# Stick-breaking attention weights in log space: a suffix sum by triangular products on TensorE instead of a multiplicative scan on VectorE

### What is the reference?

```python
def stick_breaking(q, k, v):            # per block of 128 queries t, over keys s
    z = jnp.einsum('bqhd,bshd->bhqs', q[:, t0:t1], k[:, :t1]) * scale
    strict = s_idx[None, :] < t_idx[:, None]
    log_keep = jnp.where(strict, jax.nn.log_sigmoid(-z), 0.0)
    suffix = lax.cumsum(log_keep, axis=3, reverse=True) - log_keep
    A = jnp.where(strict, jnp.exp(jax.nn.log_sigmoid(z) + suffix), 0.0)
    out = jnp.einsum('bhqs,bshd->bqhd', A, v[:, :t1])
```

### Which lines change?

The scores are computed with keys on the partitions (`triangle(pa, k_b, q_b)`), so nothing is turned round later. ScalarE copies the scaled scores to `z` and makes softplus from Abs, Exp and Ln, with VectorE's maximum and addition. GpSimd masks `sp`, VectorE splits it into `sp_hi` and `sp_lo`, and TensorE sums it over keys with products against a triangle and a matrix of ones: 12 fp32r matmuls of 512, 384 or 256 columns and four fp32 matmuls of 128 columns, in place of ten transposes. VectorE subtracts the sum from `z`, GpSimd masks the result, and ScalarE takes its exponential.

```diff
+        tri_r = sb("tri_r", [P, P], F32R)
...
             for h in range(HEADS):
...
                 gp.wait_ge(S["silu_done"], h + 1)
                 gp.dma_start(k_a[0:DQK_A, :], silu[DQK_A:P, :]).then_inc(S["ka_landed"], 16)
-                gp.wait_ge(S["z_sb"], 2 * h + 2)
-                for buf, fill, name in ((keep, 1.0, "keep_masked"), (beta, 0.0, "beta_masked")):
-                    for i in range(TB):
-                        d = buf[:, LOW[i] + P * i:LOW[i] + P * (i + 1)]
-                        gp.affine_select(out=d, in_=d, compare_op=ALU.is_gt, fill=fill, base=0,
-                                         pattern=[[-1, P]], channel_multiplier=1).then_inc(S[name], 1)
+                gp.wait_ge(S["sp_done"], h + 1)
+                for i in range(TB):
+                    d = sp[:, TRI[i]:TRI[i] + P]
+                    gp.affine_select(out=d, in_=d, compare_op=ALU.is_gt, fill=0.0, base=0,
+                                     pattern=[[1, P]], channel_multiplier=-1).then_inc(S["sp_masked"], 1)
...
+                gp.wait_ge(S["arg_b_done"], h + 1)
+                for i in range(TB):
+                    d = z[:, TRI[i]:TRI[i] + P]
+                    gp.affine_select(out=d, in_=d, compare_op=ALU.is_gt, fill=NEG, base=0,
+                                     pattern=[[1, P]], channel_multiplier=-1).then_inc(S["arg_b_masked"], 1)
...
                 a.wait_ge(S["z_made"], h + 1)
                 a.wait_ge(S["rows_stored"], 16)
-                a.activation(beta[:, :], pa[:, 0:TRI_COLS], ACT.Sigmoid, scale=HD_B ** -0.5).then_inc(S["z_sb"], 1)
+                a.activation(z[:, :], pa[:, 0:TRI_COLS], ACT.Copy, scale=HD_B ** -0.5).then_inc(S["z_sb"], 1)
+                a.wait_ge(S["z_sb"], h + 1)
                 a.wait_ge(S["conv"], 4 * h + 4)
-                a.activation(keep[:, :], pa[:, 0:TRI_COLS], ACT.Sigmoid, scale=-HD_B ** -0.5).then_inc(S["z_sb"], 1)
+                a.activation(sp[:, :], z[:, :], ACT.Abs).then_inc(S["sp_act"], 1)
+                a.wait_ge(S["sp_act"], 3 * h + 1)
+                a.activation(sp[:, :], sp[:, :], ACT.Exp, scale=-1.0).then_inc(S["sp_act"], 1)
                 a.wait_ge(S["tile_made"], n + 5)
                 a.activation(v_aT[:, :], proj[:, 0], ACT.Copy).then_inc(S["tile_free"], 1)
+                a.wait_ge(S["sp_act"], 3 * h + 2)
+                a.activation(sp[:, :], sp[:, :], ACT.Ln, bias=1.0).then_inc(S["sp_act"], 1)
 
                 a.activation(silu[:, :], conv[:, :], ACT.Sigmoid).then_inc(S["silu_sig"], 1)
...
-                a.wait_ge(S["a_turned_b"], h + 1)
-                a.activation(aT[:, :], pa[:, 0:TRI_COLS], ACT.Copy).then_inc(S["a_b"], 1)
+                a.wait_ge(S["arg_b_masked"], 4 * h + 4)
+                a.activation(z[:, :], z[:, :], ACT.Exp).then_inc(S["a_b"], 1)
 
                 a.wait_ge(S["num_made"], h + 1)
...
+                v.wait_ge(S["sp_act"], 3 * h + 3)
+                v.scalar_tensor_tensor(sp[:, :], z[:, :], 0.0, sp[:, :], ALU.max, ALU.add).then_inc(S["sp_done"], 1)
                 v.wait_ge(S["silu_sig"], h + 1)
                 v.tensor_tensor(silu[:, :], silu[:, :], conv[:, :], ALU.mult).then_inc(S["silu_done"], 1)
-                v.wait_ge(S["keep_masked"], 4 * h + 4)
-                for i in (3, 2, 1, 0):
-                    n = P * (i + 1)
-                    x, o = keep[:, LOW[i]:LOW[i] + n], kept[:, LOW[i]:LOW[i] + n]
-                    v.tensor_tensor_scan(o[:, ::-1], x[:, ::-1], ones[:, 0:1].broadcast_to([P, n]), 1.0, ALU.mult, ALU.mult)\
-                        .then_inc(S["kept"], 1)
-                v.wait_ge(S["beta_masked"], 4 * h + 4)
-                v.wait_ge(S["kept"], 4 * h + 4)
-                v.tensor_tensor(beta[:, 0:TRI_COLS - 1], beta[:, 0:TRI_COLS - 1], kept[:, 1:TRI_COLS], ALU.mult)\
-                    .then_inc(S["a_done"], 1)
+                v.wait_ge(S["sp_masked"], 4 * h + 4)
+                v.tensor_copy(sp_hi[:, :], sp[:, :]).then_inc(S["sp_hi"], 1)
+                v.wait_ge(S["sp_hi"], h + 1)
+                v.tensor_tensor(sp_lo[:, :], sp[:, :], sp_hi[:, :], ALU.subtract).then_inc(S["sp_lo"], 1)
                 split_lo(ga + 2, 1, 1)
...
+                v.wait_ge(S["c_made"], h + 1)
+                v.tensor_tensor(z[:, :], z[:, :], pa[:, 0:TRI_COLS], ALU.subtract).then_inc(S["arg_b_done"], 1)
 
                 v.wait_ge(S["num_sq"], 4 * h + 4)
...
                 t_.wait_ge(S["qk_normed"], 2 * h + 2)
-                for i in range(TB):
-                    mm = t_.matmul(pa[:, LOW[i]:LOW[i] + P * (i + 1)], q_b[:, P * i:P * (i + 1)], k_b[:, 0:P * (i + 1)],
-                                   start=True, stop=True)
-                mm.then_inc(S["z_made"], 1)
+                triangle(pa, k_b, q_b).then_inc(S["z_made"], 1)
...
-                t_.wait_ge(S["a_done"], h + 1)
+                t_.wait_ge(S["sp_lo"], h + 1)
                 t_.wait_ge(S["v_sb"], 2 * h + 2)
-                for j in range(TB):
-                    for i in range(j, TB):
-                        o = TRI[j] + P * (i - j)
-                        mm = t_.transpose(pa[:, o:o + P], beta[:, LOW[i] + P * j:LOW[i] + P * (j + 1)], ident[:, :])
-                mm.then_inc(S["a_turned_b"], 1)
+                for i in range(TB):
+                    mms = [(tri_r if i2 == i else ones_r, i2, s_) for i2 in range(i, TB - 1) for s_ in (sp_hi, sp_lo)]
+
+                    mms.append((tri if i == TB - 1 else ones, TB - 1, sp))
+                    for q, (w, i2, s_) in enumerate(mms):
+                        mm = t_.matmul(pa[:, TRI[i] + P * (i2 - i):TRI[i] + SEQ - P * i], w[:, :],
+                                       s_[:, TRI[i2]:TRI[i2] + SEQ - P * i2], start=(q == 0), stop=(q == len(mms) - 1))
+                mm.then_inc(S["c_made"], 1)
...
-                weighted(pa[:, 0:512], lambda i: v_b[:, P * i:P * (i + 1)], aT).then_inc(S["pv_b_made"], 1)
+                weighted(pa[:, 0:512], lambda i: v_b[:, P * i:P * (i + 1)], z).then_inc(S["pv_b_made"], 1)
```

More of the change, by code:

```diff
@@ L127, in program @@
         y_lo = at("y_lo", 16 * K, [P, KT, SEQ], F32R)
-        kept = at("kept", 37 * K, [P, TRI_COLS])
+        sp_hi = at("sp_hi", 32 * K, [P, TRI_COLS], F32R)
+        sp_lo = at("sp_lo", 37 * K, [P, TRI_COLS], F32R)
         sq_hi = at("sq_hi", 32 * K, [P, 2, SEQ], F32R)
         sq_lo = at("sq_lo", 36 * K, [P, 2, SEQ], F32R)
-        beta = at("beta", 42 * K, [P, TRI_COLS])
-        keep = at("keep", 47 * K, [P, TRI_COLS])
-        aT = at("aT", 47 * K, [P, TRI_COLS])
+        z = at("z", 42 * K, [P, TRI_COLS])
+        sp = at("sp", 47 * K, [P, TRI_COLS])
         decay = at("decay", 52 * K, [P, TRI_COLS])
@@ L141, in program @@
         qk_pad = at("qk_pad", 47 * K, [P, 3 + SEQ])
+        tri = at("tri", 89.25 * K, [P, P])
         col = sb("col", [P, TB])
@@ L396, in _ @@
             gp.tensor_copy(ones_r[:, :], ones[:, :]).then_inc(S["consts"], 1)
+            gp.affine_select(out=tri[:, :], in_=ones[:, :], compare_op=ALU.is_ge, fill=0.0, base=0,
+                             pattern=[[-1, P]], channel_multiplier=1).then_inc(S["consts"], 1)
+            gp.affine_select(out=tri_r[:, :], in_=ones[:, :], compare_op=ALU.is_ge, fill=0.0, base=0,
+                             pattern=[[-1, P]], channel_multiplier=1).then_inc(S["consts"], 1)
             gp.wait_ge(S["rows_ready"], 1)
@@ L418, in _ @@
                                      pattern=[[1, P]], channel_multiplier=-1).then_inc(S["p_masked"], 1)
+                gp.wait_ge(S["arg_b_done"], h + 1)
[3 more added lines that the diff above has]
+                                     pattern=[[1, P]], channel_multiplier=-1).then_inc(S["arg_b_masked"], 1)
             x_tiles = x_in.rearrange("(t p) d -> p t d", p=P)
-            gp.wait_ge(S["a_done"], HEADS)
+            gp.wait_ge(S["c_made"], HEADS)
             for t in (0, 1):
@@ L883, in _ @@
             split_lo(1, 1, 1)
-            v.wait_ge(S["consts"], 7)
+            v.wait_ge(S["consts"], 9)
             v.wait_ge(S["rows_act"], 3)
@@ L1323, in _ @@
             mm.then_inc(S["tile_made"], 2)
-            t_.wait_ge(S["consts"], 7)
+            t_.wait_ge(S["consts"], 9)
             def gate_rows():
@@ L1376, in head @@
                 t_.wait_ge(S["tile_free"], n + 5)
-                t_.wait_ge(S["z_sb"], 2 * h + 2)
+                t_.wait_ge(S["z_sb"], h + 1)
                 for m, vT in enumerate((v_bT, v_aT)):
```

### What does the profiler show before the change?

One profiled execution on the slowest core, in us unless ns is written; L12 is line 12 of the kernel. 1 busy time (PEld: TensorE's weight loads), 2 busy tenths in 40 slices (PEclk: granted clock), 3 DMA queues, 4 the chain that ended last, 5 costly groups with the idle time before them and its releaser, 6 DMA issues.

```text
span 1273.0 us, 15937 instructions
## 1 busy us (share of the span) xinstructions
PE 1247.4 (98%) x5864; PEld 1008.9 (79%) x5864; DVE 686.8 (54%) x1171; ACT 609.2 (48%) x902; POOL 67.4 (5%) x152
## 2 busy tenths in 40 slices
PE   6999999999999999999999999999999999999998
PEld 5787887888788888788888888887877777677787
DVE  6545445444635545543342443444368989666671
ACT  5745555554555563441331322435366655656820
POOL 1101010110101020000000000000000000000000
PEclk9999999999999999999999999999999999999999
DMA  6323222232222234123131222223213233534611
GB/s 216 113 75 102 75 71 74 70 111 74 82 74 91 74 114 154 37 100 132 66 132 66 99 99 99 96 106 142 85 67 108 100 109 133 206 125 156 257 67 66
DMA packets 26488, 134.38 MB, mean 106 GB/s; under 512 B 3320, under 2 KB 4408, under 8 KB 13648
## 3 DMA queue, kind: packets, MB, share of 16 engines
q1 hardware_dynamic: 16992, 107.49, 24.4%
q0 software_dynamic: 4848, 16.92, 4.0%
q10 hardware_dynamic: 4608, 9.44, 2.0%
HBM read 121.23 MB, written 11.55 MB: 104 GB/s over the span
## 4 chain that ended last, share of the span: by engine, by line
PE 84%; DVE 10%; ACT 3%; issue 2%; DMA 0%; ACTq 0%; DVEq 0%; SPq 0%
PE proj L293 73%; DVE idx L1215 2%; DVE w_lo L266 2%; DVE top L1211 2%; PE pm L1345 1%; PE pm L1398 1%; PE pa L1352 1%; PE pa L1371 1%; DVE p_sb L1194 1%; ACT p_sb L748 1%; PE pa L1557 1%; ACT w_hi L260 1%; PE pa L1392 1%; DVE idx L1108 1%; PE pa L1380 1%
## 5 line engine op out<-in xcount | busy, mean ns | idle before, releaser
L293 PE MATMUL proj<-h_hi,w_hi 128*128 128x512 f32 x960 | 382.7, 399 | 2.9 <-DVE w_lo L266 1.0
L293 PE MATMUL proj<-h_hi,w_lo 128*128 128x512 f32 x960 | 374.3, 390 | 0.0
L293 PE MATMUL proj<-h_lo,w_hi 128*128 128x512 f32 x960 | 373.8, 389 | 0.0
L266 DVE TENSOR_TENSOR w_lo<-w_raw,w_hi 128x2048 fp32r<-128x2048 f32 x100 | 227.9, 2290 | 90.1 <-ACT w_hi L260 89.2
L260 ACT ACTIVATE w_hi<-w_raw 128x2048 fp32r<-128x2048 f32 x100 | 189.9, 1915 | 145.7 <-PE proj L293 140.0
L293 PEld LDWEIGHTS proj<-h_hi,w_hi 128*128 128x128 f32 x960 | 180.3, 188 | 46.2 <-issue 8.4
L293 PEld LDWEIGHTS proj<-h_lo,w_hi 128*128 128x128 f32 x960 | 180.4, 188 | 38.9 <-issue 2.9
L293 PEld LDWEIGHTS proj<-h_hi,w_lo 128*128 128x128 f32 x960 | 180.2, 188 | 38.1
L293 PE MATMUL proj<-w_hi,act_hi 128*128 128x512 f32 x256 | 99.6, 389 | 0.0
L293 PE MATMUL proj<-w_hi,act_lo 128*128 128x512 f32 x256 | 99.6, 389 | 0.0
L293 PE MATMUL proj<-w_lo,act_hi 128*128 128x512 f32 x256 | 99.6, 389 | 0.0
(11 more groups left out here) (381 smaller groups left out, 1665.6 us busy)
## 6 DMA issues: line engine op xcount, KB each, us to landing
w_raw<-in_wall SPq DMA_DIRECT2D x100, 1024.0 KB, 5.0
gates<-gate_st ACTq DMA_DIRECT2D x24, 256.0 KB, 2.0
m_all<-gates POOLq DMA_DIRECT2D x2, 1280.0 KB, 6.9
x_res<-in_x ACTq DMA_DIRECT2D x4, 512.0 KB, 4.8
bc<-gate_rows POOLq DMA_DIRECT2D x8, 256.0 KB, 3.4
x_res<-in_x POOLq DMA_DIRECT2D x4, 512.0 KB, 4.4
x<-x_res POOLq DMA_DIRECT2D x1, 2048.0 KB, 9.2
g_all<-gates POOLq DMA_DIRECT2D x1, 2048.0 KB, 13.7
```

Of the source, the lines that this page charges most:

```text
L266: nc.vector.tensor_tensor(w_lo[:, slot, 4 * half:4 * half + 4, :], w_raw[:, half], w_hi[:, slot, 4 * half:4 * half + 4, :], ALU.subtract)\
L293: mm = nc.tensor.matmul(proj[:, bank, 0:cols if tokens else 512], lhsT, rhs, start=(k == 0 and q == 0), stop=(k == kts - 1 and q == 2))
```

### What were the times without the change?

| what | value |
|---|---|
| time, median of 3 | 1274.88 us |
| the profiled execution | 1274.68 us, span 1273.0 us |
| PE busy | 1247.4 us (98%) |
| DVE, ACT, POOL busy | 54%, 48%, 5% |
| chain that ended last | PE 84%, DVE 10%, ACT 3%, issue 2% |
| granted TensorE clock | full in every slice |
| one head of the loop (330.0 to 386.2 us) | 56.2 us, PE busy 56.2 us |
| the same stretch, DVE and ACT busy | 28.3 us and 31.0 us |

### What happened to the run time?

New time over old: 1.0158, so slower.

The changed kernel took 1295.64 us, the median of 4 runs (1294.82 to 1296.83); the kernel before took 1275.12 us beside it (4 runs). The ratio is 1.0158, 95% interval 1.0141 to 1.0176: the change made the kernel slower by 20.5 us.

A forecast was written before the change was run, and what follows sets the result against it. The prediction took TensorE to bound the head loop: 1274.9 us plus 13 us of added TensorE work plus 6 us of stalls for k_a gave 1294 us, range 1285 to 1303.

The forecast's parts named there:

- What bounds: Head loop: TensorE is busy for all 56.2 us of a head, so work added to it is paid in full.
- relief of VectorE: Head loop: work taken from VectorE is worth nothing, since TensorE bounds.
- The products: Sum over keys, per head: matmuls add 2.7 us on TensorE, transposes removed save 1.1; net 1.6 us, 13 over eight.
- The wait: Before the mLSTM scores: k_a issued 2.4 us later, stalling TensorE 0.5 to 1 us per head, 4 to 8 in all.
- The chain behind the sum: Subtraction to normalisation: covered, ending 0.4 us before tile 7 does; a miss would add up to 1 us per head.
- The softplus split: Ahead of the sum over keys: the splits end about 5 us before the sum needs them, so no cost.

### Why was the prediction right?

**The main cause.** The change makes the kernel slower by 20.5 us (1275.12 to 1295.64) for two reasons, both in the loop over eight heads. The sum over keys by matrix products takes 2.75 us of TensorE per head where ten transposes took 1.09: with the other cause removed, replacing the products by ten transposes (the attention weights are then not those of the reference) took the kernel from 1288.81 to 1275.69 us, 13.1 us. And silu's sigmoid stands behind a longer row of ScalarE work, so that the transfer of its lower half to `k_a`, an operand of the mLSTM scores, lands after TensorE wants it: with silu alone moved ahead of Abs, Exp and Ln, the changed kernel fell from 1295.64 to 1288.81 us, 6.8 us. Together that is 19.9 of the 20.5 us; the kernel before differed by 0.7 us between the two sets of runs, so the rest is not clear of noise.

**What bounds.** The prediction held that TensorE bounds the head loop, busy for all of a head's 56.2 us, so that work added to TensorE is paid in full and work taken from VectorE is worth nothing. That TensorE bounds held. With both causes removed but all the new work of ScalarE, VectorE and GpSimd left in, the kernel took 1275.69 us against 1275.85 before, a ratio of 0.9997 (0.9988 to 1.0007). ScalarE had 16.7 us more to do there, and VectorE 4.6 us more, and it cost nothing. That relief of VectorE is worth nothing was not tested: the scans went, but VectorE's busy time rose, from 686.8 to 692.1 us in the changed kernel.

**The products.** Predicted: fp32r columns at the rate of a projection tile, fp32 columns at the rate of the score triangle, less the transposes: 1.6 us per head, 13 us in all. Measured: 1.66 us by the chain, 13.1 us by the runs. The 5.5 us for a tile, by which it took the rate, is that of tiles 4 and 7 (5.48 and 5.49 us); tile 6 took 5.67, and by it the products would be 0.06 us dearer per head. Taking the rate from a group with the same data type and the same widths was enough; the narrow products fall in line. In the changed kernel's timeline the first product of 256 columns starts at 72.59 us and the next at 72.71, and those of 512 columns are 0.23 us apart. The Trainium skill, in "TensorE: Matmul & The Clock Gate", section "Back-to-back issue gap", gives N / 2.4 + 2.5 ns for the isolated gap of a matmul at the full clock, 216 ns at 512 columns. The trace's 0.23 us lies somewhat above that, and by the page's formula the twelve products would take 1.74 us, an estimate, instead of the 1.8 us predicted. For a stream of weight loads and matmuls, which these products are, the same section gives about 131 ns at 512 columns. The trace does not agree with that, and the measurement decides.

**The wait.** Predicted: the transfer to `k_a` issued 2.4 us later than before, behind the logarithm, and a stall of 0.5 to 1 us per head, 4 to 8 us. Measured: 5.8 us of idle time over the eight heads, 0.64 us in a common head, and 6.8 us by the runs. What set it was the order on ScalarE. The copy of `v_aT` waits for tile 4, which ends at 351.30, and stands ahead of the logarithm. So the sigmoid came only after the copy, the logarithm and the table load (1.27 and 1.28 us), and VectorE's product and the 2.15 us of the transfer followed. ScalarE before, where silu's sigmoid stands right behind the copy, and after:

```profile
336.76 0.60 ACT L537 ACTIVATE v_aT<-proj 128x512 f32<-128x512 f32 x1 [1.57 <-PE proj L293]
337.25 0.62 ACT L539 ACTIVATE silu<-conv 128x512 f32<-128x512 f32 x1
```

```profile
351.33 0.60 ACT L550 ACTIVATE v_aT<-proj 128x512 f32<-128x512 f32 x1 [1.39 <-PE proj L295]
351.82 1.27 ACT L552 ACTIVATE sp<-sp 128x1280 f32<-128x1280 f32 x1
353.10 1.28 ACT L554 ACT_TABLE_LOAD   x1
354.40 0.63 ACT L554 ACTIVATE silu<-conv 128x512 f32<-128x512 f32 x1
```

From the start of that copy to the issue of the transfer it was 2.14 us before (336.76 to 338.90) and 4.72 us after (351.33 to 356.05), 2.6 us more. The cost of switching the table is also in the Trainium skill, "ScalarE: Activation LUTs", section "What ACT_TABLE_LOAD costs": 1,283 ns for the load and 1,380 ns of drain, 2.66 us in all. The load agrees, 1.28 us; the further 1.38 us is not in this trace, where the logarithm ends at 353.09, the load starts at 353.10 and the sigmoid at 354.40. By the page's sum the wait would have been about 1.4 us longer in each head, an estimate; the measurement decides.

**What the prediction left out.** It counted a wait at its length. A wait between dense stretches also lets the granted clock fall from 2.4 to 1.2 GHz in some heads: in the profiled execution of the changed kernel one tile took 7.19 instead of 5.67 us at a granted clock of 0.51. That is 1.5 us, inside the range, and about as much as the forecast of 1294 us was short of the 1295.64 measured. It matters more as the wait grows: with one more pass of 1.27 us on ScalarE ahead of the sigmoid, the idle time went from 5.8 to 14.8 us, 9.0 us more, but the kernel went from 1295.64 to 1318.56 us, 22.9 more, with a granted clock of 0.50 to 0.64 behind the wait in six of eight heads. The Trainium skill says in "TensorE: Matmul & The Clock Gate", section "HAM oscillation — how this bites in real kernels", that a wait for a DMA between groups of matmuls can put TensorE back to half rate; these traces agree in part: the changed kernel's clock fell, to 0.51, behind one of its eight waits, where the page's example has it in every round. For the kernel with the longer wait, the same sum without the clock (1274.9 us, 13 us of products and 15 us of waits) gives 1303 us, and it took 1318.56.

**The chain behind the sum.** Predicted: subtraction, masks, exponential, squares and normalisation end some 0.4 us before tile 7, the tile behind the sum, does. The timeline shows VectorE's last step of it and TensorE's next use:

```profile
375.41 0.69 DVE L978 TENSOR_TENSOR sq_k<-pm,tok 128x512 f32<-128x512 f32 x1 [0.51 <-ACT tok L576]
376.42 0.59 PEld L1417 LDWEIGHTS pm<-ident,sq_k 128*128 128x128 f32 x4
```

It ends at 376.10 us, 0.7 us before tile 7 does (376.82 in the chain). TensorE, still in tile 7, starts to load the first block of it at 376.42: 0.3 us to spare, and no wait for it in any head. The softplus split, predicted to end about 5 us before the sum needs it, ends at 360.00, 6.2 us before the sum's first product at 366.17.

### What carries over to other kernels?

Where one engine is busy without a gap, price a change by the work it puts on that engine, at the rate of a group with the same type and width, and then walk the fixed program order of the engines around it for everything that now comes later, not only for the data the change is about. Here a third of the loss came from an operand of the other attention, `k_a`, which the change does not touch, and a reordering of three instructions took it back. An idle gap of TensorE can cost more than its length: 9.0 us more of waits cost 22.9 us here. So a wait in a loop is worth removing even where it is short.

### What was not expected of the hardware?

The fall of the granted clock follows the waits in no fixed way. Waits of about the same length, 0.64 us, were followed by a full clock in most heads of the changed kernel and by 0.53 in the last head of the kernel with the transposes and silu left late, where a wait of 0.98 us was followed by full speed. Waits of 1.8 to 2.1 us were followed by 0.50 to 0.64 in six heads and, after 1.8 us, by full speed in two. One fall cost between 1.5 and 3.3 us. Nor does it take this wait to lower the mean clock of an execution: the kernel before never waits for `k_a`, and of its 13 executions six took 1276.62 to 1277.34 us at a mean clock of 0.999, and seven took 1274.90 to 1275.85 us at 1.000. Where in the kernel that was, no trace here shows. What decides it in a given head stays open.

The transfer to `k_a` took 2.1 to 2.7 us where it was issued late in the tile, and 3.8 to 5.1 us in the kernel with silu moved forward. Nothing waited for it there. In one head of that kernel a weight transfer of 1,024 KB ran at the same time, with a DMA share of 0.50 from 345.4 to 349.6 us, where the changed kernel had 0.26 during the transfer from 356.0 to 358.2 us. That it is the reason was not tested.
